# Layer 0 of an expert lookup gathers 8 KB pairs of rows for four ranks of 32 tokens

## The chip, the cores and the metric

The kernel runs on one core of a Trainium2 chip. The metric is the device time of one execution in microseconds (us); lower is better. The core has TensorE (PE, with its weight loads as PEld), VectorE (DVE), ScalarE (ACT), GpSimd (POOL) and SyncE (SP), and 16 DMA engines that serve them. The kernel is written by hand in Bass: each engine has its own list of instructions, runs it in order, and waits on semaphores.

## The reference

Two model blocks follow one another on 256 tokens of width 1024, all in float32. The first block has two layers; each mixes tokens (attention, Fourier and pooling branches, a gated sum) and then looks up experts. Layer 0 does this for two streams, x (called x0 in the kernel) and a context (c0); layer 1 only for x (x1). The change is in the lookup of layer 0, cut here to what matters:

```python
def _peer(h, w_pq, peer_keys, peer_down, peer_up):
    ...                                            # scores of 8 heads against two sets of 128 keys
    top_s, pos = lax.top_k(cand, PEER_TOPK)        # 16 experts per head and token: 128 per token
    eidx = jnp.take_along_axis(cidx, pos, axis=-1)
    gate = jax.nn.softmax(top_s, axis=-1)
    ...
        a = jnp.einsum("tkd,td->tk", peer_down[ee], hh)   # one dot product per token and expert
        act = gg * jax.nn.gelu(a)
        return jnp.einsum("tk,tkd->td", act, peer_up[ee]) # weighted sum of rows of 1024
```

Each token takes 128 rows of `peer_down` and 128 rows of `peer_up` (16384 x 1024 each, 4 KB a row). For 256 tokens and two streams that is 131,072 rows of 4 KB, or 537 MB, in layer 0. The second block (feed-forward, convolution, attention) isn't touched.

## The kernel before

A stream's lookup runs in two halves of 128 tokens (t = 0, 1), one token on each partition. The four halves of layer 0 (x0 t 0, x0 t 1, c0 t 0, c0 t 1) follow one another; then come the two of x1 after some 150 us of other work. The i-th of a token's 128 experts is its rank i.

**Layer 0 before.** A half has 16 groups of 8 ranks (`GROUPS`, `GROUP`). `rows` has eight places of 4 KB per partition.

- POOL gathers with an indirect DMA (L2813) one row of 4 KB for each of 128 tokens, first the 8 down rows of a group, then the 8 up rows of the group before it, always into the same eight places. A place is free once its one user is done with it: VectorE for a down row, TensorE for an up row.
- VectorE (L2323) multiplies a down row with the token's h, which lies in PSUM (`h_ps`), and sums it: one number per token. After eight of these it makes the first part of the gelu for all eight (L2329, L2331), ScalarE does the tanh (L1794), VectorE finishes it and multiplies by the gate (L2337, L2340), and spreads the result with a mask (L2347).
- The up rows are gathered in another layout: four ranks of 32 tokens. TensorE moves the eight activations over to it with small matmuls (L1196), ScalarE builds weights of 128x32 from them (L1790), and TensorE adds the weighted rows to PSUM (L1209), two matmul calls of 512 columns per gather, into two of the four quarters of 32 partitions. A call shows as two records in the trace.
- `tokens` (L1752, ScalarE) copies h of 128 tokens into `h_ps` once per half.

**Layer 1 (x1), which the change leaves as it is.** Down and up rows lie side by side in one table `peer1`, so POOL gathers rows of 8 KB (L2859), 256 times, into eight places of 8 KB (`both`: four in `rows`, three in `kvmem`, one in `h[1]`). A place is held until TensorE has added its up half (L1174, weights of 128x128). VectorE makes the gelu for every two gathers (L2289 to L2300), and waits in it for ScalarE's tanh.

**The work beside the gathers.** The other stages of the kernel are laid by hand beside the gathers, in slots of four ranks, two slots to a group (`beside_x0`, `beside_c0`). Layer 0 has 128 such slots; 61 of them hold at least one weight chunk of up to 1 MB (64 chunks in all), and a stage with a chunk is 32 matmuls of 128x256 or their like on TensorE. `route` stages are VectorE's choice of the top 16 (halves 0 and 1 of each). SyncE loads a chunk into a ring of three as soon as the stage that used the place is done. In x0 and c0 TensorE runs the stages of the first slot of a group, then the up rows of the group before, then the stages of the second slot. In x1 TensorE does at each slot: the stages, then the up rows of the last gather of the slot before and of the first three of this slot.

`JOINED` names the halves whose gathers follow the half before without a gap; the sum of a half is then taken up by VectorE some gathers into the next.

Of the kernel before, what the change touches and what calls it, by code (L numbers as in the profile page):

```python
# [13 lines left out]
P = 128  # L14
D = 1024
# [4 lines left out]
H = 8  # L20
# [30 lines left out]
SUM_AT = 6  # L51
# [43 lines left out]

def scoring(r):

    return [[("take", r)], [("pq", r, 0)], [("pq", r, 1)], routes(r, 0, (0, 8))[0:4], [("pq", r, 2)]]
# [21 lines left out]
def begin(r, slots):  # L120

    slots[0] += [("pq", r, 3)] + ([("moved", r, 0, 8), ("pq", r, 4)] if r == "x0" else []) + routes(r, 0, (1,))
    slots[1] += [("pq", r, 5 if r == "x0" else 4)] + routes(r, 0, (9,))[0:2]
    slots[2] += routes(r, 0, (9,))[2:]
    for n, c in ((2, 6), (3, 7), (4, 8)) if r == "x0" else ((3, 5), (5, 6), (7, 7), (9, 8)):
        slots[n].append(("pq", r, c))
    ranks = routes(r, 0, RANKS[0][4:])
    spread(slots, ranks, ((2, 1), (3, 1), (4, 2), (5, 2), (6, 2), (7, 1), (8, 1), (9, 1), (10, 1), (11, 1), (12, 2), (13, 1)))


def during(r, slots):

    out = []
    for t in range(TT):
        n, mine = 0, slots[t * 2 * GROUPS:(t + 1) * 2 * GROUPS]
        while n < GROUPS:
            m = n + 1
            if r != "x1" and not mine[2 * n] and not mine[2 * n + 1]:
                while m < GROUPS and not mine[2 * m] and not mine[2 * m + 1]:
                    m += 1  # L140
            out.append(("gather", r, t, n, m, mine[2 * n], mine[2 * n + 1]))
            n = m
# [275 lines left out]
STAGES = [st for e in ORDER for st in (e[5] + e[6] if e[0] == "gather" else [e])]  # L418
# [41 lines left out]
def build(nc, A, out):  # L460
# [19 lines left out]
    with ctx:  # L480
# [13 lines left out]
        kT = kvmem[:, 0:H * 2 * TOK].rearrange("p (h n) -> p h n", h=H)  # L494
# [25 lines left out]
        act_masked = sb("act_masked", [P, QUADS * GROUP])  # L520
        act_moved = sb("act_moved", [P, GROUP])
# [52 lines left out]
        def gate_at(run, dp, j):  # L574
# [4 lines left out]
            if run == "c0":  # L579
                n = 3 * dp + j  # L580
                if n < 2:
                    return h[0][:, 0, n * 512:(n + 1) * 512]
                if n in (2, 11):
                    return zA[n // 11].rearrange("p t n -> p (t n)")[:, 0:512]
                if n < 7:
                    return kT[:, 2 * (n - 3):2 * (n - 2), TOK:2 * TOK]
                return vv[:, n - 5, :] if n < 9 else h[0][:, 1, (n - 9) * 512:(n - 8) * 512]
# [11 lines left out]
        both += [kvmem[:, n * 2 * D:(n + 1) * 2 * D] for n in range(3)] + [h[1][:, :, :].rearrange("p t n -> p (t n)")]  # L599
        at[0] = 0  # L600
# [16 lines left out]
        kT2 = kT[:, :, 0:TOK]  # L617
        qT2 = kT[:, :, TOK:2 * TOK]
# [24 lines left out]
        ROT_GATHER = [0, 1, 2]  # L643
        MOVE = 3
# [11 lines left out]
        row_in = [sem(f"row_in{n}") for n in range(GROUP)]  # L656
# [5 lines left out]
        down_done, upp_done, h_copied = sem("down_done"), sem("upp_done"), sem("h_copied")  # L662
        gelu_step, gelu_in, gelu_th, act_ready, diag_ready = (sem(n) for n in (
            "gelu_step", "gelu_in", "gelu_th", "act_ready", "diag_ready"))
# [3 lines left out]
        act_made, act_sent, act_copied = sem("act_made"), sem("act_sent"), sem("act_copied")  # L668
# [69 lines left out]
        def is_group(n, which):  # L738

            return isinstance(n, int) and n == which  # L740

        def groups(eng, n0, n1, body):

            lo, hi = max(n0, 2), min(n1, GROUPS - 1)
            for n in range(n0, min(n1, 2)):
                body(n)
            if hi - lo > 1:
                with eng.Fori(lo, hi) as n:
                    body(n)
            elif hi - lo == 1:  # L750
                body(lo)
            if n1 == GROUPS and n0 < GROUPS:
                body(GROUPS - 1)
# [5 lines left out]
        def _(pe):  # L759
# [259 lines left out]
            def att(run, i):  # L1019
# [10 lines left out]
                if i < H and nk == 2:  # L1030
                    b = job(("s", run, i))
                    for t in range(TT):
                        last = pe.matmul(b[:, t * TOK:(t + 1) * TOK], qT[0:QK, i, t * P:(t + 1) * P], kT[0:QK, i, 0:TOK], start=True, stop=True)
                    ended(last, ("s", run, i))
                elif i < H:
                    for t in range(TT):
                        key = ("s", run, i, t)
                        ended(pe.matmul(job(key)[:, 0:nk * P], qT[0:QK, i, t * P:(t + 1) * P], kT[0:QK, i, 0:nk * P], start=True, stop=True), key)
# [108 lines left out]
            def moved(run, t, k):  # L1147
# [4 lines left out]
                for i in range(QUADS):  # L1152
                    last = pe.matmul(b[QUAD * i:QUAD * (i + 1), 0:n], quad_id, eq[:, n * i:n * (i + 1)],
                                     start=True, stop=True, tile_position=(0, QUAD * i), skip_group_check=True)
                ended(last, ("ix", (run, t, k)))

            def take(run):
                for b in [MOVE] + TAKEN:
# [19 lines left out]
            def gather(run, t, n0, n1, beside_a, beside_b):  # L1178

                G = GATHER_NO[run, t]  # L1180
                if run == "x1":
                    for part_, stages in enumerate((beside_a, beside_b)):
# [5 lines left out]
                    if i == 2 * PAIRS - 2:  # L1188
                        both_ups(i + 1)
                    return  # L1190

                def move(g, G=G):

                    pe.wait_ge(act_ready, g + (GROUPS * G + 1))
                    for i in range(QUADS):
                        ins = pe.matmul(ps[QUAD * i:QUAD * (i + 1), MOVE, 0:GROUP], quad_id, act_masked[:, GROUP * i:GROUP * (i + 1)],  # L1196
                                        start=True, stop=True, tile_position=(0, QUAD * i), skip_group_check=True)
                    ins.then_inc(act_sent, 1)

                def up(g, first=False, last=False, G=G):  # L1200
                    pos_ = 31 if last and G + 1 not in JOINED else 2 * g + 2
                    if first and G:
                        pe.wait_ge(sum_read, G)
                    for j in range(GROUP):
                        pe.wait_ge(row_in[j], 16 * (32 * G + 1) + 16 * pos_)
                        pe.wait_ge(diag_ready, 8 * g + (P * G + j + 1))
                        for half in range(2):
                            qd = QUAD * ((j + 2 * half) % QUADS)
                            ins = pe.matmul(ps[qd:qd + QUAD, UPB + half, :], quad_w[:, j, :], rows[:, j, half * 512:(half + 1) * 512],  # L1209
                                            start=(first and j < QUADS), stop=(last and j >= GROUP - QUADS), tile_position=(0, qd), skip_group_check=True)  # L1210
                        ins.then_inc(upp_done, 1)

                if n0 <= 1 < n1 and G == 0:
                    taken(pe, run, [MOVE] + TAKEN[0:2])

                def group(n, stages_a=()):
                    if not is_group(n, 0):
                        move(n - 1)
                        run_stages(stages_a)
                        up(n - 1, first=is_group(n, 1))  # L1220
                    elif G in JOINED:
                        move(GROUPS - 1, G - 1)
                        run_stages(stages_a)
                        up(GROUPS - 1, last=True, G=G - 1)
                    else:
# [1752 lines left out]
```

## Time and profile before

| | |
|---|---|
| median of 3 runs | 3824.97 us (3817.31 to 3825.6) |
| the profiled execution, its own time | 3830.48 us |
| its span, first to last instruction | 3828.6 us |
| TensorE, VectorE busy | 3067.8 us (80%), 2452.6 us (64%) |
| GpSimd, ScalarE busy | 1228.8 us (32%), 970.8 us (25%) |
| layer 0's gathers, first and last issue | 374.4 and 1880.5 us |
| x1's gathers, first and last issue | 2036.2 and 2707.5 us |
| mean rate of all DMA | 302 GB/s |

Shares are of the span and are averages over stages with different limits. The profile also gives, for any stretch, what each engine was busy, the clock granted to TensorE and what the DMA engines moved.

### The profile page before, as it was taken

Reading aid. Unit: us, or ns where it says so; the run is one execution under the profiler, and the core shown is the slowest. Engines: PE = TensorE matmul, PEld = TensorE weight load, DVE = VectorE, ACT = ScalarE, POOL = GpSimd, SP = SyncE. Lnnn points to the kernel's source line nnn. Section 1 sums busy time; section 2 is a strip of 40 time slices with the busy share of each in tenths; the row PEclk is TensorE's granted clock in tenths of the full one; section 3 lists DMA queues with packets and bytes.
Section 4 is the critical chain, followed back from the end, with each engine's and each line's share of the span. In section 5 each row is a group of like instructions: output and inputs, shape, how many; then the busy total and the mean of one; then the engine's idle time right before and its main releaser. Section 6 shows DMA issues by size and latency. Waiting matters only on the chain.

```text
span 3828.6 us, 42583 instructions
## 1 busy us (share of the span) xinstructions
PE 3067.8 (80%) x15018; PEld 1930.0 (50%) x15018; DVE 2452.6 (64%) x5511; ACT 970.8 (25%) x2143; POOL 1228.8 (32%) x1309
## 2 busy tenths in 40 slices
PE   5999776778775775676688877778798889999899
PEld 2587532233341231222256423333597789897798
DVE  2444888565569787545455887876665866565564
ACT  2332111120111111111131111112233543334433
POOL 0000566665567666666402334333100000000000
PEclk8999888888897887888889999989999989999999
DMA  7665999999999999999717999999654145454354
GB/s 294 254 238 208 385 409 393 394 394 380 378 411 391 411 405 393 410 409 409 312 61 320 390 407 418 411 412 412 247 182 164 63 147 195 160 193 165 131 176 154
DMA packets 237314, 1156.88 MB, mean 302 GB/s; under 512 B 26961, under 2 KB 27729, under 8 KB 165970
## 3 DMA queue, kind: packets, MB, share of 16 engines
q0 software_dynamic: 184320, 805.39, 52.5%
q1 hardware_dynamic: 52818, 349.25, 24.8%
q8 instruction: 98, 1.61, 0.2%
q14 instruction: 78, 0.64, 0.0%
HBM read 1153.49 MB, written 1.05 MB: 302 GB/s over the span
## 4 chain that ended last, share of the span: by engine, by line
PE 42%; DMA 26%; DVE 17%; POOL 7%; issue 5%; ACT 2%; SPq 0%; DVEq 0%; POOLq 0%; ACTq 0%
DMA rows<-in_peer_up,diag 13%; PE ps L1271 9%; PE ps L1272 9%; PE ps L1273 9%; POOL rows L2813 7%; DMA rows<-in_peer_down,idx 5%; PE ps L1174 4%; PE ps L1209 4%; DMA rows<-in_peer,idx 4%; DMA h_ctx<-in_peer,idx 3%; DVE rows L2323 3%; DVE shared L2556 1%; PE ps L882 1%; DVE rows L2289 1%; PE ps L1098 1%
## 5 line engine op out<-in xcount | busy, mean ns | idle before, releaser
L1209 PE MATMUL ps<-rows,diag 128*32 128x512 f32 x2048 | 588.3, 761 | 402.6 <-DMA rows<-in_peer_up,diag 396.9
L2323 DVE CUSTOM_DVE_ANT_0 rows<-rows,ps 128x1024 f32<-128x1024 f32 x512 | 614.9, 1220 | 348.5 <-DMA rows<-in_peer_down,idx 334.1
L2813 POOL DMA_INDIRECT rows<-in_peer_down,idx x512 | 486.9, 951 | 661.9 <-DVE gates L2276 373.9
L2813 POOL DMA_INDIRECT rows<-in_peer_up,diag x512 | 483.6, 944 | 248.6 <-DVE a L2323 136.9
L1209 PEld LDWEIGHTS ps<-rows,diag 128*32 128x32 f32 x2048 | 82.4, 121 | 868.5 <-DMA rows<-in_peer_up,diag 840.2
L1271 PE MATMUL ps<-hT_hi,w_hi 128*128 128x256 f32 x1792 | 509.8, 284 | 8.9 <-DVE hT_lo L2468 8.9
L1272 PE MATMUL ps<-hT_hi,w_lo 128*128 128x256 f32 x1792 | 511.8, 286 | 0.0
L1273 PE MATMUL ps<-hT_lo,w_hi 128*128 128x256 f32 x1792 | 510.5, 285 | 0.0
L2873 POOL TENSOR_TENSOR ss<-nwt,minus_half 128x1 f32<-128x1 f32 x24 | 13.2, 550 | 1102.0 <-DVE nwt L2008 1102.0
L1271 PEld LDWEIGHTS ps<-hT_hi,w_hi 128*128 128x128 f32 x1792 | 344.9, 192 | 14.4 <-issue 13.4
L2458 DVE TENSOR_TENSOR w_lo<-wring,w_hi 128x2048 fp32r<-128x2048 f32 x120 | 274.7, 2291 | 113.7 <-ACT w_hi L1851 112.4
L1273 PEld LDWEIGHTS ps<-hT_lo,w_hi 128*128 128x128 f32 x1792 | 344.0, 192 | 0.0
L1272 PEld LDWEIGHTS ps<-hT_hi,w_lo 128*128 128x128 f32 x1792 | 342.8, 191 | 0.1
L1174 PE MATMUL ps<-rows,diag 128*128 128x512 f32 x512 | 255.7, 651 | 85.9 <-ACT diag L1768 78.9
L1851 ACT ACTIVATE w_hi<-wring 128x2048 fp32r<-128x2048 f32 x120 | 229.2, 1911 | 118.4 <-DMA wring<-in_wdn 84.9
L2859 POOL DMA_INDIRECT rows<-in_peer,idx x128 | 122.8, 960 | 403.7 <-PE ps L1174 240.8
L1174 PE MATMUL ps<-kvmem,diag 128*128 128x512 f32 x384 | 189.6, 640 | 62.9 <-ACT diag L1768 62.8
L1174 PEld LDWEIGHTS ps<-rows,diag 128*128 128x128 f32 x512 | 101.9, 207 | 234.1 <-issue 117.1
L2289 DVE CUSTOM_DVE_ANT_0 rows<-rows,ps 128x1024 f32<-128x1024 f32 x128 | 153.9, 1219 | 70.3 <-DMA rows<-in_peer,idx 67.0
L1073 PE MATMUL ps<-hT,wring 128*128 128x256 f32 x768 | 175.4, 387 | 1.6 <-ACT hT L1530 0.9
L1125 PE MATMUL ps<-hT,wring 128*128 128x256 f32 x768 | 174.8, 387 | 1.9 <-ACT hT L1530 1.9
L1125 PEld LDWEIGHTS ps<-hT,wring 128*128 128x128 f32 x768 | 147.6, 194 | 31.9 <-issue 11.1
(342 smaller groups left out, 4784.0 us busy)
## 6 DMA issues: line engine op xcount, KB each, us to landing
wring<-in_wgu SPq DMA_DIRECT2D x66, 1024.0 KB, 4.9
wring<-in_wdn SPq DMA_DIRECT2D x33, 1024.0 KB, 4.9
wring<-in_wG SPq DMA_DIRECT2D x32, 1024.0 KB, 8.0
wring<-in_wmod SPq DMA_DIRECT2D x29, 1024.0 KB, 8.2
wring<-in_wpq SPq DMA_DIRECT2D x24, 1024.0 KB, 7.9
rows<-in_wgu SPq DMA_DIRECT2D x22, 1024.0 KB, 4.9
rows<-in_wmod SPq DMA_DIRECT2D x19, 1024.0 KB, 7.6
rows<-in_wdn SPq DMA_DIRECT2D x11, 1024.0 KB, 4.9
```

Of the source, the lines that this page charges most:

```text
L1073: last = pe.matmul(b[:, dt * TOK:(dt + 1) * TOK], w[:, k * 256 + dt * P:k * 256 + (dt + 1) * P], hT[:, k, :], start=(k == 0), stop=(k == K ...
L1125: last = pe.matmul(b[:, hp * TOK:(hp + 1) * TOK], w[:, k * 256 + hp * P:k * 256 + (hp + 1) * P], hT[:, k, :], start=(k == 0), stop=(k == K ...
L1174: ins = pe.matmul(ps[:, UPB + half, :], diag[:, s, :], both[s][:, D + half * 512:D + (half + 1) * 512], start=(first and j == 0), stop=(la ...
L1209: ins = pe.matmul(ps[qd:qd + QUAD, UPB + half, :], quad_w[:, j, :], rows[:, j, half * 512:(half + 1) * 512], start=(first and j < QUADS), ...
L1271: pe.matmul(out_, lh[l_at], rh[r_at], start=start, stop=False, skip_group_check=skip)
L1272: pe.matmul(out_, ll[l_at], rh[r_at], start=False, stop=False, skip_group_check=skip)
L1273: return pe.matmul(out_, lh[l_at], rl[r_at], start=False, stop=stop, skip_group_check=skip)
L1851: act.activation(W2_HI[c % SLOTS2], W2[c % SLOTS2], ACT.Copy).then_inc(hi_ready, 1)
L2289: dve.tensor_tensor_reduce(out=both[c][:, 0:D], in0=both[c][:, 0:D], in1=h_ps, scale=1.0, scalar=0.0, op0=ALU.mult, op1=ALU.add, accum_out ...
L2323: dve.tensor_tensor_reduce(out=rows[:, j, :], in0=rows[:, j, :], in1=h_ps, scale=1.0, scalar=0.0, op0=ALU.mult, op1=ALU.add, accum_out=a8[ ...
L2458: dve.tensor_tensor(W2_LO[c % SLOTS2], w, W2_HI[c % SLOTS2].bitcast(f32), ALU.subtract).then_inc(lo_ready, 1)
L2813: pool.indirect_dma_start(out=rows[:, j, :], out_offset=None, in_=table, in_offset=bass.IndirectOffsetOnAxis(ap=of[:, g * GROUP + j:g * GR ...
```

## The change

- **One table, rows of 8 KB.** `peer_down` and `peer_up` of layer 0 are joined into `peer0`. 512 gathers of 8 KB rows take the place of 1024 gathers of 4 KB rows; the bytes are the same.
- **One layout.** Down and up rows of a gather both stand in the layout of four ranks of 32 tokens: partition 32q+i holds rank q of the gather's four and token 32j+i. So the dot product needs h of the same 32 tokens in all four quarters. TensorE writes it to `h_ps` (`spread_h`, eight matmul calls of 128x32 weights and 512 columns) whenever the quarter j of tokens or the set of heads changes: 48 times. ScalarE's copy of h is gone in layer 0. h of the stream must stay in SBUF throughout, so the gates of c0 that lay in `h[0]` move to `h[1]`.
- **Gates are moved too.** VectorE masks the gates as well as the indices (12 times), TensorE moves both, ScalarE copies both out (`moved`). The moving of eight activations per group (L1196, L1785, L2347) is gone.
- **Five places.** Each of 8 KB per partition: the four in `rows`, and a fifth, which is `x[1]` up to gather 164 and then part of `kvmem`. `x[1]` is loaded again from `ctx` (1 MB) ahead of c0's `out` stages. A place is held from the issue of its gather until TensorE has added the up half. The keys in `kvmem` are laid out anew for this.
- **Gelu for every two gathers**, VectorE waiting in it for the tanh, as in x1.
- **Order.** TensorE at each slot: `spread_h` if the quarter changes, the stages, the up rows of the last gather of the slot before, those of the first three of this slot. VectorE: four gathers, then the stages. ScalarE: two pairs' weights, then the stages. The `moved` stage of x0's first ranks now stands behind the third `pq` stage, ahead of the first gather. The loops over groups are gone.

```diff
-SUM_AT = 6
+SPREAD_PLACES = 5
+LENT = 164
...
+def spread_gathers(t):
+
+    return [(TOP * h0 + QUADS * s + j, j, n) for n, (h0, h1) in enumerate(SETS[t]) for j in range(QUADS) for s in range(TOP * (h1 - h0) // QUADS)]
...
+def new_quarter(n):
+    return n % P == 0 or SPREADS[n][1:] != SPREADS[n - 1][1:]
...
+        lent = x[1][:, :, :].rearrange("p t n -> p (t n)"), kvmem[:, 0:2 * D]
...
+            def spread_h(n):
...
+                for half in range(2):
+                    for i in range(QUADS):
+                        qd = QUAD * i
+                        ins = pe.matmul(h_ps[qd:qd + QUAD, half * 512:(half + 1) * 512], one_of, h[RUNS[run][0]][:, t, half * 512:(half + 1) * 512],
+                                        start=True, stop=True, tile_position=(0, qd), skip_group_check=True)
+                ins.then_inc(h_spread, 1)
+
+            def spread_up(n):
...
+                pe.wait_ge(diag_ready, n + 1)
+                for half in range(2):
+                    qd = QUAD * ((j + 2 * half) % QUADS)
+                    ins = pe.matmul(ps[qd:qd + QUAD, UPB + half, :], quad_w[:, n % GROUP, :], spread_place(n)[:, D + half * 512:D + (half + 1) * 512],
+                                    start=(n == mine[0]), stop=(n == mine[-1]), tile_position=(0, qd), skip_group_check=True)
+                ins.then_inc(upp_done, 1)
...
+                    n = P * G + HALF * (2 * n0 + part_)
+                    if new_quarter(n):
+                        spread_h(n)
+                    if n and n % P == 0:
+                        spread_up(n - 1)
+                    run_stages(stages)
+                    if n % P:
+                        spread_up(n - 1)
+                    for k in range(n, n + HALF - 1):
+                        spread_up(k)
...
+            def spread_diags(i):
...
+                act.wait_ge(gelu_step, 4 * i + 2)
+                act.activation(th8[:, cols], g2[:, cols], ACT.Tanh, scale=GELU_C).then_inc(gelu_th, 1)
+                act.wait_ge(gelu_step, 4 * i + 4)
+                for k in range(c, c + PAIR):
+                    act.activation(quad_w[:, k, :], quad_id, ACT.Copy, scale=act8[:, k:k + 1]).then_inc(diag_ready, 1)
...
+            def spread_down(n):
...
+                dve.wait_ge(row_in[k], 16 * (n // SPREAD_PLACES + 1))
+                down = spread_place(n)[:, 0:D]
+                dve.tensor_tensor_reduce(out=down, in0=down, in1=h_ps, scale=1.0, scalar=0.0,
+                                         op0=ALU.mult, op1=ALU.add, accum_out=a8[:, c:c + 1]).then_inc(down_done, 1)
+                if n % PAIR != PAIR - 1:
+                    return
...
+                if name == "out" and args == ["c0", 0, 0]:
+                    sp.wait_ge(upp_done, LENT + 1)
+                    sp.dma_start(x[1][:, :, :], A["ctx"].rearrange("(t p) d -> p t d", p=P)).then_inc(ld_c, 16)
...
+                if n >= SPREAD_PLACES:
+                    pool.wait_ge(upp_done, n - SPREAD_PLACES + 1)
+                pool.indirect_dma_start(out=spread_place(n), out_offset=None, in_=A["peer0"],
+                                        in_offset=bass.IndirectOffsetOnAxis(ap=idx_moved[t][:, col:col + 1], axis=0)).then_inc(row_in[n % SPREAD_PLACES], 16)
```

## Rows read from the trace of the kernel before

**Rows 1.** The page: VectorE and TensorE over the span, and the DMA rate in 40 slices.
```profile
PE 3067.8 (80%) x15018; PEld 1930.0 (50%) x15018; DVE 2452.6 (64%) x5511; ACT 970.8 (25%) x2143; POOL 1228.8 (32%) x1309
...
GB/s 294 254 238 208 385 409 393 394 394 380 378 411 391 411 405 393 410 409 409 312 61 320 390 407 418 411 412 412 247 182 164 63 147 195 160 193 165 131 176 154
```

**Rows 2.** Layer 0's gathers by stretch: length, engines' busy us, clock, DMA share, GB/s.
```profile
374.00:1890.00 1516.00, 1080.81 (x4699) 457.76 (x4699) 1020.61 (x2554) 236.62 (x885) 970.53 (x1024) 0.84 1.00 397
...
1132.00:1510.00 378.00, 232.49 (x990) 74.92 (x986) 310.47 (x837) 57.04 (x223) 259.02 (x272) 0.79 1.01 400
1510.00:1890.00 380.00, 267.70 (x1100) 95.36 (x1096) 193.23 (x395) 54.64 (x209) 249.41 (x265) 0.84 1.02 406
```

**Rows 3.** Stretches of 25 us, same columns: layer 0 full; x1 full; x1 starved.
```profile
1600.00:1625.00 25.00, 18.02 (x64) 5.21 (x64) 12.12 (x28) 4.77 (x16) 14.98 (x17) 0.77 1.02 410
...
2686.00:2711.00 25.00, 18.59 (x42) 7.26 (x41) 15.63 (x41) 6.29 (x16) 9.38 (x11) 1.00 1.01 422
2086.00:2111.00 25.00, 25.00 (x88) 15.90 (x87) 17.82 (x59) 4.79 (x14) 8.40 (x9) 1.00 0.77 302
```

**Rows 4.** GpSimd's DMA queue, and issue to landing in layer 0, then in x1.
```profile
q0 software_dynamic: 184320, 805.39, 52.5%
...
DMA to landing us min/median/max: 5.5/8.5/17.1
...
DMA to landing us min/median/max: 5.5/11.9/20.8
```

**Rows 5.** VectorE's groups in 374 to 1900 us: busy, mean ns, idle before.
```profile
L2323 DVE CUSTOM_DVE_ANT_0 rows<-rows,ps 128x1024 f32<-128x1024 f32 x512 | 614.9, 1220 | 348.5 <-DMA rows<-in_peer_down,idx 334.1 <-ACT ps L1752 0.5
...
L2347 DVE TENSOR_TENSOR act_masked<-act,quad 128x32 f32<-128x32 f32 x64 | 12.4, 194 | 2.2
```

**Rows 6.** VectorE in x1 in order of time: half a route, a pair, half a route.
```profile
2500.96 0.29 DVE L2223 MAX8 shared<-shared 128x8 f32<-128x128 f32 x1
...
2502.67 1.22 DVE L2289 CUSTOM_DVE_ANT_0 rows<-rows,ps 128x1024 f32<-128x1024 f32 x1
...
2505.97 1.21 DVE L2289 CUSTOM_DVE_ANT_0 rows<-rows,ps 128x1024 f32<-128x1024 f32 x1
...
2509.58 0.17 DVE L2237 CAST shared<-shared 128x32 f32<-128x32 uint32 x1
...
2512.62 1.22 DVE L2289 CUSTOM_DVE_ANT_0 kvmem<-kvmem,ps 128x1024 f32<-128x1024 f32 x1
```

**Rows 7.** In x1, from the second landing of a pair to TensorE's first matmul.
```profile
2661.02 1.22 DVE L2289 CUSTOM_DVE_ANT_0 h_ctx<-h_ctx,ps 128x1024 f32<-128x1024 f32 x1 [1.25 <-DMA h_ctx<-in_peer,idx]
...
2663.31 0.69 ACT L1768 ACTIVATE diag<-ident,act 128x128 f32<-128x128 f32 x2 [0.42 <-DVE act L2300]
...
2663.76 1.98 PE L1174 MATMUL ps<-kvmem,diag 128*128 128x512 f32 x4 [1.27 <-ACT diag L1768]
```

**Rows 8.** In x1, a stage with weights on TensorE, and GpSimd behind it.
```profile
2086.23 7.07 PE L1125 MATMUL ps<-hT,wring 128*128 128x256 f32 x32
2093.14 1.05 PE L1135 MATMUL ps<-keysT,shared 128*128 128x128 f32 x8
...
2086.67 0.93 POOL L2859 DMA_INDIRECT rows<-in_peer,idx  x1 [1.51 <-PE ps L1174]
2096.19 0.93 POOL L2859 DMA_INDIRECT rows<-in_peer,idx  x1 [8.59 <-PE ps L1174]
...
2101.71 1.22 DVE L2289 CUSTOM_DVE_ANT_0 rows<-rows,ps 128x1024 f32<-128x1024 f32 x1 [2.87 <-DMA rows<-in_peer,idx]
```

**Rows 9.** Eight gathers' up rows on TensorE back to back; one gather's up rows alone.
```profile
980.89 3.64 PE L1209 MATMUL ps<-rows,diag 128*32 128x512 f32 x32
...
1199.91 1.05 PE L1209 MATMUL ps<-rows,diag 128*32 128x512 f32 x4 [0.21 <-DMA rows<-in_peer_up,diag]
```

**Rows 10.** The first gather of layer 0, and TensorE behind the third pq stage.
```profile
374.37 1.12 POOL L2813 DMA_INDIRECT rows<-in_peer_down,idx  x1 [373.93 <-DVE gates L2276]
...
375.18 1.05 PE L1135 MATMUL ps<-keysT,shared 128*128 128x128 f32 x8
```

More of the change, by code:

```diff
@@ L134, in during @@
     for t in range(TT):
[L135 to L142, printed above, removed]
+        mine = slots[t * 2 * GROUPS:(t + 1) * 2 * GROUPS]
+        for n in range(GROUPS):
+            out.append(("gather", r, t, n, mine[2 * n], mine[2 * n + 1]))
         if (r, t) == ("x1", 0):
@@ L736, in pT_of, with spread_place @@
             return (pT, pT_odd)[hh % 2] if nk == 4 else pT[:, 2 * (hh % 2):2 * (hh % 2) + 2, :]
[L738 to L753, printed above, removed]
+        def spread_place(n):
+            k = n % SPREAD_PLACES
+            return both[k] if k < HALF else lent[n > LENT]
         block = ctx.enter_context(nc.Block())
@@ L1200, in up @@
[L1200 to L1225, printed above, removed]
-                        run_stages(stages_a)
@@ L1228, in gather @@
-                if beside_a or beside_b:
-                    group(n0, beside_a)
-                else:
-                    groups(pe, n0, n1, group)
-                run_stages(beside_b)
-                if n1 == GROUPS and G + 1 not in JOINED:
-                    move(GROUPS - 1)
-                    up(GROUPS - 1, last=True)
+                        if i == 2 * PAIRS - 2:
+                            both_ups(i + 1)
+                        continue
+                    n = P * G + HALF * (2 * n0 + part_)
@@ L2278, in route @@
                 at_mark(dve, "route", run, no)
+                if run != "x1":
+                    masked(gates[t], 512).then_inc(mark["sent"], 1)
             def both_downs(t, n):
@@ L2349, in group @@
-                def group(n, stages_a=(), stages_b=()):
-                    first = is_group(n, 0)
-                    down(n, first)
-                    run_stages(stages_a)
-                    act_of(n, first)
-                    run_stages(stages_b)
-                if beside_a or beside_b:
-                    group(n0, beside_a, beside_b)
-                else:
-                    groups(dve, n0, n1, group)
+                    else:
+                        n = P * G + HALF * (2 * n0 + part_)
+                        for k in range(n, n + HALF):
+                            spread_down(k)
@@ L2361, in weighted_sum @@
+                    run_stages(stages)
             def weighted_sum(run, half):
@@ L2860, in gather_both @@
                                             in_offset=bass.IndirectOffsetOnAxis(ap=idx[t][:, k:k + 1], axis=0)).then_inc(both_in[c], 16)
-            for run, t in GATHERS:
-                if run != "x1":
-                    gather(run, t)
+            for n in range(len(SPREADS)):
+                gather_spread(n)
             pool.wait_ge(upp_done, 4 * P)
```

257 lines of the change are left out of this document (102 added, 155 removed).

## The prediction

> **What bounds the kernel now.** I read the page first. VectorE is busy 64% and TensorE 80% over the whole span, but the DMA line stands at 380 to 411 GB/s from the fifth slice to the nineteenth [rows 1]: that is layer 0's lookup, and there neither engine is the limit. The stretches show it: from 374 to 1890 us the DMA engines are busy to 1.00 and move 397 GB/s, 1516 x 397 = 602 MB [rows 2]. In a quiet piece of it the rate is 410, and x1, with rows of 8 KB, reaches 422 [rows 3]. At 410 the 602 MB would take 1468 us, so the stretch loses only 48 us against its own best rate. After it come the attention of x1, x1's gathers and the second block, which the change leaves alone. So the change is worth what it does to these 1516 us.
>
> **What the larger rows give.** The bytes stay, since 1024 gathers of 512 KB become 512 of 1 MB. At 421.5 GB/s (x1's 422, half a unit down) the 602 MB take 1428 us, and the reload of `x[1]`, 1.05 MB, 2.5 us: 1430 us. That is 38 us below the 1468 of 4 KB rows, and 86 below the stretch as it is. The Trainium skill, "DMA: Bandwidth & Descriptors", section "Where 436 GB/s comes from", puts a ceiling of 435 GB/s on this path; by that rule no row size could bring these bytes below 1384 us, and the trace agrees in that nothing here passes 422.
>
> **GpSimd's cost goes, and it was free.** 512 instructions of 0.94 us fall away, but GpSimd was never the limit: it issues in 970 of 1516 us [rows 2] and waits for places.
>
> **VectorE.** Before: 512 dot products are 614.9 us, five small operations for each of 64 groups some 0.17 to 0.19 us each, 56 in all [rows 5]. The rest of its 1020.6 us [rows 2], 349 us, is routes and the other streams' work, and stays. After: a pair takes 2505.97 - 2502.67 = 3.30 us in x1, the wait for ScalarE's tanh in it [rows 6]; the code of a pair is the same, so 256 x 3.30 = 845 us. The sum is 1194 us, plus 12 masks of gates of up to 0.35 us, 4 us: 79% of 1516, 84% of 1430. On average that fits. It doesn't fit slot by slot. A slot of four gathers takes the DMA 4 x 1.049 MB / 421.5 = 9.95 us, with a weight chunk 12.44. VectorE takes 6.60 us and the slot's routes: half 0 is two top-16 rounds of 2502.67 - 2500.96 = 1.71 us, so 3.42, half 1 is 2512.62 - 2509.58 = 3.04 [rows 6]. Two halves make 13.1 us. The order has 13 slots with two halves and no chunk (13 x 3.1 = 41 us) and some eight with both (6 us over): **+47 us** in which the DMA waits for VectorE.
>
> **TensorE and the places.** This is the step I trust most to cost time. Before, an up row waits in its place for TensorE alone, a down row for VectorE alone, and the next rows land meanwhile. After, a place is held through dot product, gelu, weights, TensorE's stage, up rows, and then the next gather's latency. Take the last gather of a slot and call its landing 0. Down, gelu and weights until TensorE can start: 2663.76 - 2661.02 = 2.74 us [rows 7]. TensorE first does the up rows of its partner, 3.64 / 8 = 0.46 [rows 9]; then, in program order, the next slot's stage, 7.07 if it has a chunk [rows 8]; then this gather's up rows, 1.05 [rows 9]. Then GpSimd may issue, and the row lands no sooner than 5.5 us later, the shortest of 256 [rows 4]. Sum: 16.8 us. In that time the DMA has only the four other places and one chunk to move, so for its steady pace the fifth landing after 0 should come at 5 x 2.49 + 2.49 = 14.9. The excess is 1.9 us. x1 shows just this, with eight places: GpSimd issues at 2086.67, stands 8.59 us behind TensorE's stage until 2096.19, the row lands for 2101.71, and the rate in that piece is 302 GB/s [rows 3, 8].
>
> Where the quarter changes, TensorE first writes h: 16 records at the pace of 32 in 3.64 us, 1.82 us [rows 9] (bounds: 1.8 if four quarters run at once, as there; 4 x 1.82 = 7.3 if they ran one after another). I take 1.8, as shape and quarters are those of the row. The excess is then 3.7 us.
>
> A slot with a chunk and none in the next slot pays it in full: the order has 40, of them 21 at a change of quarter: 19 x 1.9 + 21 x 3.7 = 114 us. Chunks in both slots give the DMA 24.9 us of work against 16.8 + 3 x 2.49 = 24.3, so these 21 pay only at their 7 changes, 1.2 each: 8. Sum **+122 us**. Seventeen of the 40 lie where VectorE binds as well (x0's and c0's routes); I take back 25 us for what would be paid twice.
>
> **Small parts.** The first gather now waits for the `moved` stage, which stands behind the third `pq` stage on TensorE. That ends in the records of 375.18 us; with two small evacuations the first issue comes some 3 us after the old 374.37 [rows 10]: **+3**. ScalarE has no load to speak of (236.6 of 1516 us [rows 2]); leaving out its copies of h is worth nothing. SyncE waits for up rows of gather 164 ahead of the reload; the chunks queued behind it are for slots at 180 and later, so it costs nothing, or a few us if TensorE is late. Of the 48 us lost before, most are VectorE's and TensorE's beside c0's attention and projections; I carry **10 us** over, the rest being in the terms above.
>
> **Sum.** 1430 + 47 + 122 - 25 + 3 + 10 = 1587 us against 1516: **+71 us**. The profiled execution was 3830.5 us (span 3828.6), so it would be 3902; the median lies 5.5 us below it, 3825 + 71 = **3896 us**.
>
> **The rivals.**
>
> *The places suffice; the rate decides.* The chain above is a worst case per slot. On average a place may be away 5 x 1516 / 512 = 14.8 us at the old pace, 14.0 at 1430. Issue to landing 5.5, the partner 1.2, the way to TensorE and through it some 4 make 10.7; if the stages in between add under 3.3 us, the DMA never runs dry. Then the gain is the rate's 38 us: 3787 us. It decides at a mean hold below 8.5 us after landing. For it speaks that x1 is full most of the time; against it that x1 has eight places and runs dry even so [rows 3, 8], and that TensorE has 1081 us of work over 128 slots [rows 2], some 6 us of stages in each. Beside it: the same page of the Trainium skill, section "Anatomy of one DMA — SWDGE (gpsimd) path", gives each gather a fixed 2.0 us beside its bytes. By that rule half as many gathers would spare 512 x 2.0 = 1024 us; the trace doesn't agree, since gathers overlap in the queue and 410 against 422 GB/s is all that shows.
>
> *Only VectorE binds.* Without the term of the places: 1430 + 47 + 3 + 36 of the old losses = 1516, no change: 3825 us. For it speaks that from 1132 to 1510 VectorE has 310.5 us [rows 2], and its 136 gathers there get dearer by 1.65 - 1.33 = 0.32 us each (1.22 and an eighth of a group's gelu before): 354 of 378, and of 359 at the new rate.
>
> *Writing h is dear.* At 7.3 us the 48 changes cost 5.5 us more each, 264 in all, half of it hidden where VectorE has a route to do anyway: +130 to +264 on the forecast, 4030 us and more.
>
> **Chances.** The forecast's mechanism 0.50, the rate's 0.18, VectorE alone 0.22 (of it 0.04 faster, 0.08 no change, 0.10 slower), h dear or a wait that I don't see 0.10. Within 0.2% (7.6 us) is what a measurement of this kernel can't tell from no change. Faster 0.22, same 0.08, slower 0.70. The forecast's own range: without the shared 25 us and with all of the old 48 it would be 3960; with half of the chain's cost 3840. The whole range reaches from the edge of the rate's rival to just short of dear h: 3795 to 3990.
>
> **What would show it.** Packets on GpSimd's queue: 184320 for 1280 gathers, 144 each [rows 4], so 110592 for 768. Quiet pieces of layer 0 at 421 GB/s, and others at 300 to 380 that begin with a stage of 7 us on TensorE, GpSimd idle for TensorE's up rows 4 us and more at a time. VectorE waiting for rows less than the 334 us of before [rows 5] in the route stretches, and for TensorE's writing of h at changes of quarter. 256 pairs at 3.3 us. h written in about 1.8 us. The stretch from first to last issue about 1580 us long. It would be wrong if the issue to landing under five places is hidden by the others' transfers, if up rows get in between stages sooner than the order says, or if the stages with chunks are shorter than 7 us.

## The result and the profile after

The changed kernel takes 4208.8 us (median of 9 runs, 4196.0 to 4224.3) against 3822.1 before (10 runs beside them): ratio 1.101, 95% interval 1.0991 to 1.1029. It is slower, as forecast, but by 387 us and not by 71. The profiled execution's span is 4214.9 us where it was 3828.6, and the granted clock's mean is 0.877 where it was 0.900.

The page of the kernel after, its engines and the DMA rate in 40 slices, the same lines as [rows 1]:

```profile
PE 3220.5 (76%) x15370; PEld 1997.0 (47%) x15370; DVE 2568.6 (61%) x6215; ACT 1012.5 (24%) x2275; POOL 745.3 (18%) x797
...
GB/s 268 272 240 234 302 319 292 291 336 340 305 337 315 310 320 303 293 325 318 320 338 251 85 363 387 421 397 419 415 279 189 165 46 175 200 161 184 136 175 159
...
q0 software_dynamic: 110592, 805.36, 48.8%
```

The packets are the 110592 of 8 KB rows. Where layer 0 moved 380 to 411 GB/s, it now moves 291 to 340, with no full slice in all of layer 0; x1 behind it reaches 421, where it had 418. The stretches of the kernel after (length, busy us of PE, PEld, DVE, ACT, POOL, clock, DMA share, GB/s), to be held against [rows 2, 3]: layer 0's gathers, and the best of its pieces of 25 us.

```profile
378.00:2271.00 1893.00, 1235.11 (x4998) 527.04 (x4987) 1129.60 (x3242) 275.67 (x1007) 486.96 (x512) 0.80 0.83 316
...
830.00:855.00 25.00, 18.19 (x66) 9.04 (x66) 9.60 (x25) 4.15 (x14) 5.56 (x7) 0.86 1.01 421
```

Nearly the whole loss is here: 1893 us where it was 1516, +377 of the 386 between the two profiled executions. (The first gather starts 4.3 us later, and from layer 0's last to x1's first it is 5.6 us more; x1's gathers themselves take 670 us and took 671.) The DMA is busy to 0.83 instead of 1.00, VectorE 60% and TensorE 65%: over the stretch nothing is full. The waits say what each stands for (who waited, for whom, us in total, times, longest):

```profile
POOL rows L2793 <- PE ps L1201: 1073.7, 274, 20.1
...
DVE rows L2304 <- DMA rows<-in_peer,diag: 425.2, 273, 11.0
...
POOL kvmem L2793 <- PE ps L1201: 181.6, 48, 13.2
...
DVE kvmem L2304 <- DMA kvmem<-in_peer,diag: 99.5, 46, 11.1
POOL x_ctx L2793 <- PE ps L1201: 98.7, 21, 19.3
```

That is a ring. GpSimd stands 1354 us for up rows on TensorE to give a place free; VectorE, which waited 334 us for rows before [rows 5], now waits 525 in these two rows, and 42 more for the rows in `x_ctx`. No engine is overloaded; each waits for the round trip of a place.

From the records of all 512 gathers I worked out the life of a place in layer 0, mean us of each step:

```
issue to landing 8.49 | landing to its dot product 1.08 | dot product to gelu's end 3.41 | weights 0.46
weights to first up row 3.11 | up rows 1.30 | to the next issue 0.71 | together 18.6
```

18.6 us for five places is 3.7 us a gather, and 511 x 3.70 = 1892 us: the stretch. (That five places, always in use, and the mean trip give the pace holds by construction; the finding is the length of the trip.) For a full DMA the trip had to be 14.0.

One trip in order of time, TensorE and then GpSimd, kernel after (start, duration, engine, what, idle before it and its releaser):

```profile
2009.39 1.07 PE L1201 MATMUL ps<-rows,diag 128*32 128x512 f32 x2 [1.36 <-ACT diag L1772]
2009.51 1.07 PE L1188 MATMUL ps<-h_ctx,ident 128*32 128x512 f32 x2
2010.25 1.07 PE L1201 MATMUL ps<-rows,diag 128*32 128x512 f32 x2
2010.37 3.81 PE L1188 MATMUL ps<-h_ctx,ident 128*32 128x512 f32 x14
2014.10 7.17 PE L1069 MATMUL ps<-hT,wring 128*128 128x256 f32 x32
...
2022.27 1.92 PE L1201 MATMUL ps<-rows,diag 128*32 128x512 f32 x12
...
2011.60 0.94 POOL L2793 DMA_INDIRECT rows<-in_peer,diag  x1 [2.34 <-PE ps L1201]
2023.60 0.94 POOL L2793 DMA_INDIRECT rows<-in_peer,diag  x1 [11.07 <-PE ps L1201]
2024.84 0.94 POOL L2793 DMA_INDIRECT rows<-in_peer,diag  x1 [0.30 <-issue]
2026.09 0.94 POOL L2793 DMA_INDIRECT rows<-in_peer,diag  x1 [0.30 <-PE ps L1201]
2027.33 1.94 POOL L2793 DMA_INDIRECT kvmem<-in_peer,diag  x1 [0.30 <-issue]
```

TensorE writes h (L1188), with the up rows of the gather before it running among these records (L1201), runs a stage of 7.17 us and then does the up rows of three gathers at once. GpSimd issues nothing for 11 us, and then four gathers in a bunch. From 2012 to 2024 us TensorE is busy throughout and the DMA moves 207 GB/s:

```profile
2012.00:2024.00 12.00, 12.00 (x60) 7.13 (x54) 6.08 (x16) 2.40 (x9) 0.93 (x2) 0.94 0.60 207
```

### The profile page after: what moved, and what is told of

Read it like the earlier page. It is cut to its first block, busy times and chain, and to the rows that moved or that the text cites. A ratio compares the mean times of both kernels' runs of the same rounds, so it can differ in the third digit from the quotient of the medians.

```text
span 4214.9 us, 43022 instructions
## 1 busy us (share of the span) xinstructions
PE 3220.5 (76%) x15370; PEld 1997.0 (47%) x15370; DVE 2568.6 (61%) x6215; ACT 1012.5 (24%) x2275; POOL 745.3 (18%) x797
## 3 DMA queue, kind: packets, MB, share of 16 engines
q0 software_dynamic: 110592, 805.36, 48.8%
HBM read 1154.53 MB, written 1.05 MB: 274 GB/s over the span
## 4 chain that ended last, share of the span: by engine, by line
PE 48%; DMA 26%; DVE 17%; issue 3%; ACT 3%; POOL 2%; SPq 0%; DVEq 0%; POOLq 0%; ACTq 0%
DMA rows<-in_peer,diag 15%; PE ps L1265 8%; PE ps L1267 8%; PE ps L1266 8%; PE ps L1201 5%; PE ps L1069 4%; PE ps L1171 4%; DMA kvmem<-in_peer,diag 3%; DMA rows<-in_peer,idx 3%; DMA h_ctx<-in_peer,idx 3%; DVE rows L2304 3%; PE ps L1121 2%; POOL rows L2793 1%; PE ps L876 1%; DMA x_ctx<-in_peer,diag 1%
## 5 line engine op out<-in xcount | busy, mean ns | idle before, releaser
L1201 PE MATMUL ps<-rows,diag 128*32 128x512 f32 x1640 | 515.2, 758 | 456.5 <-ACT diag L1772 451.4
L2304 DVE CUSTOM_DVE_ANT_0 rows<-rows,ps 128x1024 f32<-128x1024 f32 x410 | 497.3, 1219 | 472.5 <-DMA rows<-in_peer,diag 425.2
L2793 POOL DMA_INDIRECT rows<-in_peer,diag x410 | 389.5, 950 | 1493.1 <-PE ps L1201 1073.7
L1201 PEld LDWEIGHTS ps<-rows,diag 128*32 128x32 f32 x1640 | 85.7, 124 | 810.2 <-ACT diag L1772 672.7
L1769 ACT ACTIVATE th<-g 128x2 f32<-128x2 f32 x256 | 52.0, 203 | 1485.2 <-DVE g L2313 1485.2
L2278 DVE CUSTOM_DVE_ANT_0 rows<-rows,ps 128x1024 f32<-128x1024 f32 x128 | 153.7, 1219 | 67.1 <-DMA rows<-in_peer,idx 63.6
L1069 PE MATMUL ps<-hT,wring 128*128 128x256 f32 x768 | 189.5, 409 | 0.0
L1069 PEld LDWEIGHTS ps<-hT,wring 128*128 128x128 f32 x768 | 156.5, 207 | 47.8 <-issue 24.3
L1121 PE MATMUL ps<-hT,wring 128*128 128x256 f32 x768 | 174.1, 386 | 1.0 <-ACT hT L1524 1.0
```

Source lines behind the costliest of these rows:

```text
L1069: last = pe.matmul(b[:, dt * TOK:(dt + 1) * TOK], w[:, k * 256 + dt * P:k * 256 + (dt + 1) * P], hT[:, k, :], start=(k == 0), stop=(k == K ...
L1121: last = pe.matmul(b[:, hp * TOK:(hp + 1) * TOK], w[:, k * 256 + hp * P:k * 256 + (hp + 1) * P], hT[:, k, :], start=(k == 0), stop=(k == K ...
L1201: ins = pe.matmul(ps[qd:qd + QUAD, UPB + half, :], quad_w[:, n % GROUP, :], spread_place(n)[:, D + half * 512:D + (half + 1) * 512], start ...
L2278: dve.tensor_tensor_reduce(out=both[c][:, 0:D], in0=both[c][:, 0:D], in1=h_ps, scale=1.0, scalar=0.0, op0=ALU.mult, op1=ALU.add, accum_out ...
L2304: dve.tensor_tensor_reduce(out=down, in0=down, in1=h_ps, scale=1.0, scalar=0.0, op0=ALU.mult, op1=ALU.add, accum_out=a8[:, c:c + 1]).then_ ...
L2793: pool.indirect_dma_start(out=spread_place(n), out_offset=None, in_=A["peer0"], in_offset=bass.IndirectOffsetOnAxis(ap=idx_moved[t][:, col ...
```

## The experiments

Four theories of the loss. P: the mean hold of a place over the number of places sets the time. L: 8 KB rows in the layout of four ranks are slow by themselves. C or V: the engines' work for a gather (C), or VectorE's alone (V), is the bound. H: the 48 writings of h are. Differences below are between medians; by the ratios to the kernel before, which ran beside each, the gains are up to 8 us smaller. Code is cut to what matters; "..." marks what is left out.

**Two more places, in part of layer 0.** The K and V buffers are free between c0's gates and x1's keys.

```diff
+EXTRA = (184, 359)
...
+        free = list(range(BASE_PLACES)) + ([5, 6] if EXTRA[0] <= n < EXTRA[1] else [])
+        p = min(free, key=lambda m: last.get(m, -1))
...
-                c, k = n % GROUP, n % SPREAD_PLACES
+                c, k = n % GROUP, PLACE_OF[n][0]
```

> The changed kernel with seven places instead of five for layer 0's gathers 184 to 358: two more 8 KB places in the K and V buffers, which nothing uses in that part of the kernel. The computation is the same. Theory P (a place is held 18.6 us from its issue to the next issue into it, issue to landing 8.5 and after it 10.1, so five places allow a gather only each 3.7 us): over these 175 gathers the time falls from 3.66 us each towards 2.8 to 3.0, which is 115 to 150 us, so 4209 becomes 4060 to 4095; the landing gets longer (over 10 us) since more is in flight. Theory L (rows of 8 KB in the layout of four ranks move more slowly by themselves): no change, 4200 to 4220, and the granted clock and rate of that stretch as they were. Theory C (TensorE and VectorE's chain for a gather is itself 3.5 us or more of work): a gain of at most 25 us.

Measured: 4111.7 us, ratio 1.0773 (1.0738 to 1.0807) against 1.101: 97 us less, where 115 to 150 were expected. Gathers 184 to 358 took 3.16 us each where they had taken 3.65. The piece of this kernel with seven places:

```profile
1060.00:1610.00 550.00, 402.60 (x1736) 174.50 (x1735) 407.21 (x1216) 89.27 (x323) 166.03 (x175) 0.85 0.93 373
```

The same work of every engine as with five places, in 550 us instead of about 635, at 373 GB/s. L and C fall: rows and engines allow it. Of the 114 us between the two profiled executions these gathers make 86. Another 27 lie in gathers 0 to 183, where both kernels have the same five places; the granted clock there is 0.83 against 0.82, and what makes this part is not shown. The gain stays under what I gave, because the trip grew from 18.4 to 21.9 us: landing 8.2 to 10.1, and a landed row then waits 3.3 us for VectorE's dot product, which takes them in order.

**The up rows ahead of the stages.**

```diff
-                    if n and n % P == 0:
+                    if n:
                         spread_up(n - 1)
                     run_stages(stages)
-                    if n % P:
-                        spread_up(n - 1)
```

> The changed kernel with one step moved: in each slot TensorE does the up rows of gather n-1 before the slot's share of the stages, not after it. The computation is the same. Theory P with O (the up rows of a slot's first gather wait behind a stage of 7 us, in the mean 3.1 us from weights to up rows, and the place is held as long): the hold falls by up to 2.4 us, a fifth of it per gather, 0.3 to 0.48 us times 511: 150 to 245 us if nothing takes its place, and half of it, 60 to 120, if the stages then delay the next gather's weights instead. So 4209 becomes 3965 to 4150. Theory L: within 10 us of 4209.

Measured: 4121.9 us, ratio 1.0779 (1.0754 to 1.0805), 87 us less, inside what was expected of the second case. From weights to up rows it is 1.95 us instead of 3.11, but landing to dot product 1.55 instead of 1.08; the trip is 17.7 and a gather 3.53 us. So the stage ahead of the up rows does cost, and moving it gives back about a quarter of the loss (87 of 387 us), not all of it.

**h written four times instead of 48.**

```diff
 def new_quarter(n):
-    return n % P == 0 or SPREADS[n][1:] != SPREADS[n - 1][1:]
+    return n % P == 0
```

> The changed kernel with h written 4 times instead of 48 in layer 0, so it leaves out the rewriting, and the dot products of the other quarters use an old h. The 48 writings take TensorE 160.8 us in all. Theory H (they lie on the chain that holds the places, so most of their time shows): 44 fewer of 3.35 us is 147 us, of which 75 to 147 comes off: 4060 to 4135. Theory P with a place held by the mean chain, in which a writing delays only one slot of four gathers or so: 3.35 us of 10.7 gathers' time, shared over five places, 44 x 3.35 x (4 or 5 gathers held)/5 = 120 to 147 at most, and at least a third of that, 50. If writing h is hidden: within 10 us of 4209.

Measured: 4198.8 us, ratio 1.0996 (1.0972 to 1.102); the interval overlaps that of the changed kernel, so between nothing and some 20 us. Theory H falls, and so does the price I gave it. TensorE has 704 records fewer, but is busy for only 44 us less, 1191.1 instead of 1235.1. The stretch of this kernel:

```profile
376.00:2259.00 1883.00, 1191.07 (x4284) 506.27 (x4282) 1130.80 (x3242) 275.62 (x1007) 485.93 (x512) 0.77 0.84 318
```

Its up rows became slower. The same group, in the kernel after (first) and in this one (second), both within layer 0's gathers:

```profile
L1201 PE MATMUL ps<-rows,diag 128*32 128x512 f32 x1628 | 511.4, 758 | 447.5 <-ACT diag L1772 442.4 <-DVE mb L2339 4.8
```

```profile
L1201 PE MATMUL ps<-rows,diag 128*32 128x512 f32 x1626 | 537.1, 794 | 472.5 <-ACT diag L1772 467.6 <-DVE mb L2339 4.8
```

A record's mean went from 758 to 794 ns while the clock granted in the stretch fell from 0.80 to 0.77, and the trip shortened by 0.1 us only (18.59 to 18.49). Of the 44 us, 10 came off the stretch (1893 to 1883) and 34 came back as idle time of TensorE, most of it waiting for weights.

**x1's gathers in the kernel before, held to five places.** A test of P without any part of the change.

```diff
-                    if no >= GROUP:
-                        pool.wait_ge(both_up, no - GROUP + 1)
+                    if no >= 5:
+                        pool.wait_ge(both_up, no - 5 + 1)
```

> The kernel before, with x1's gathers of 8 KB rows held to five places where it has eight; nothing else is changed. In before, x1's gathers land 11.4 us after issue and hold a place 21.2 us with eight places. Theory P (five places of 8 KB do not carry the full rate whichever layer uses them): a place's hold with less in flight is 5.5 to 8.5 us to landing and about 9 behind it, 15 to 18 us, so a gather takes 3.0 to 3.5 us where it took 2.66: 3822 becomes 3900 to 4030. Theory L (the layout of layer 0, four ranks and a spread h, is what is slow, and not the number of places): 3815 to 3845.

Measured: 3997.8 us, ratio 1.0462 (1.0445 to 1.048): 178 us more from one number, as P had it, and L falls. x1's gathers in this kernel, and below them the same in the kernel before with eight places:

```profile
2036.00:2886.00 850.00, 590.90 (x1244) 253.50 (x1243) 528.67 (x1517) 130.46 (x414) 244.25 (x256) 0.88 0.87 323
```

```profile
2036.00:2708.00 672.00, 527.48 (x1231) 234.81 (x1229) 515.66 (x1506) 129.13 (x409) 244.28 (x256) 0.93 0.99 404
```

323 GB/s is what layer 0 has after the change (316). Issue to landing is 7.5 us in the mean instead of 11.4, behind the landing 9.3 instead of 9.8; the trip is 16.7 us, and 16.7 / 5 = 3.33 us a gather. This is the clearest of the runs: five places of 8 KB don't carry the DMA in x1 either, with other weights, no writing of h and another layout. How short the hold would have to be for five to do is the sum above, 14.0 us; no run came near it.

**Gelu for one gather at a time.** The change makes the gelu for two gathers at once, where the kernel before made it for eight; here it is made for each by itself.

```diff
...
-                if n % PAIR != PAIR - 1:
-                    return
-                i, t, (col, j, _) = n // PAIR, n // P % TT, SPREADS[n - 1]
-                cols = slice(c + 1 - PAIR, c + 1)
+                i, t, (col, j, _) = n, n // P % TT, SPREADS[n]
+                cols = slice(c, c + 1)
...
```

> The changed kernel with gelu for each gather by itself instead of for two at once: four small VectorE instructions, one tanh and one weight instruction per gather. The computation is the same. Theory P (the mean hold of a place sets the time): the first gather of a pair no longer waits for the landing and the dot products of the second, which is some 3 us of its 18.6 now (from down to act 3.4 in the mean over both), so the mean hold falls by about 1 to 1.5 us, 0.2 to 0.3 us per gather: 100 to 150 us less, 4060 to 4110. Against it, TensorE takes each slot's up rows in order behind a stage, so what a gather gains may be spent in that wait: then 0 to 50 less. Rival V (VectorE and ScalarE's small instructions for one gather, about 1.6 us twice instead of once, take the chain's place): 4209 to 4290, slower than with two at once.

Measured: 4122.1 us, ratio 1.0794 (1.0773 to 1.0815): 87 us less, a little short of the 100 to 150 of P and more than what the wait behind a stage was to leave, though VectorE's busy time in the stretch rose from 1129.6 to 1284.3 us:

```profile
377.00:2181.00 1804.00, 1238.00 (x4990) 502.07 (x4986) 1284.32 (x4258) 354.32 (x1261) 482.96 (x512) 0.79 0.84 332
```

More work and less time: from dot product to gelu's end a place is held 2.24 us instead of 3.41, and the trip is 17.7. The first of a pair no longer waits for the second; but landed rows wait longer for VectorE, 1.80 us instead of 1.08, which takes part of the gain. V falls for five places.

**Seven places and the up rows first.** Both edits above together.

> Seven places for gathers 184 to 358 and the up rows ahead of the stages together; the computation is the same. Alone they gave 97 and 87 us. Theory P: both act through hold divided by places; with seven places the 175 gathers took 3.16 us at a hold of 21.9, and 1.2 us less hold there is 0.17 us a gather, 30 us of those; the other 337 gathers gain as in the run of up rows first, 0.16 us each, 55. So 4209 - 97 - 85 = 4015 to 4045. If TensorE's work per slot has become the bound with seven places, up rows first gives nothing for them: 4050 to 4060.

Measured: 4032.1 us, ratio 1.0568 (1.055 to 1.0586): 177 us less, close to the sum of the two (97 and 87) and as P had it. The piece with seven places:

```profile
1031.00:1563.00 532.00, 401.14 (x1732) 172.50 (x1732) 406.58 (x1215) 89.52 (x323) 165.64 (x174) 0.86 0.95 386
```

3.06 us a gather and 0.95 of the DMA: over its whole layer 0 the kernel before took 1516 / 512 = 2.96 us for the same bytes. So with seven places the loss in these gathers is almost gone, and at the forecast's 1430 us, 2.79 a gather, about a tenth of their time is left for more places.

**Four places, the up rows first.** The edit of the second run, with `BASE_PLACES = 4`.

> The up rows ahead of the stages, with four places instead of five for the whole of layer 0; to be read against the run of up rows first with five places (4122). The computation is the same. Theory P: a place's hold of 17.7 us with five places falls to 16 to 17 since fewer are in flight (a gather issued with one ahead of it landed in 7.9, with two in 8.9), and 16 to 17 by four is 4.0 to 4.25 us a gather, where it was 3.53: 240 to 370 us more, 4360 to 4490. Theory L or C (rows or engine work are slow by themselves, whatever the places): within 60 us of 4122.

Measured: 4324.3 us, ratio 1.1315 (1.1296 to 1.1335), 202 us above five places: P's direction and order of size, less than the 240 to 370 that I gave, since the trip shrank further than I thought, to 15.7 us. Landing took 7.6 us, and landed rows were taken after 0.6 us instead of 1.6.

**Seven places, up rows first, gelu for one.** All three edits.

> All three together: seven places for gathers 184 to 358, up rows ahead of the stages, gelu for each gather by itself. The computation is the same. Theory P: the sum of the parts, less where two of them shorten the same wait: 3930 to 4000. If gelu for one costs more than it gives, above the run without it (4015 to 4060).

Measured: 4032.7 us, ratio 1.0552 (1.0532 to 1.0572): no better than without gelu for one, and above the 3930 to 4000 I gave to P. The parts don't add. With seven places a row now lies 7.0 us landed ahead of its dot product, and VectorE, which waits only 17 us for rows in these 562, is the engine in the way:

```profile
1031.00:1593.00 562.00, 418.86 (x1732) 168.27 (x1730) 455.32 (x1554) 116.06 (x409) 164.55 (x174) 0.83 0.92 365
```

455.3 us busy plus 47.4 in the wait for tanh is 503 of 562. There theory V holds: 3.23 us a gather, more than the 3.06 with gelu for two. With five places it depends on the part of layer 0: in the last 128 gathers gelu for one still gained (3.14 us a gather against 3.36), in the first 184 it gave nothing (3.56 in both kernels).

The law that the runs share, all numbers worked out from the records of the gathers named:

```
                            places  landing  behind it  trip   us a gather
up rows first, four            4      7.6       8.2     15.7      3.92
x1 of before, held to five     5      7.5       9.3     16.7      3.33
up rows first                  5      8.3       9.4     17.7      3.53
gelu for one                   5      8.8       9.0     17.7      3.53
the change                     5      8.5      10.1     18.6      3.70
seven and up rows, 184-358     7     10.5      10.9     21.4      3.06
x1 of before                   8     11.4       9.8     21.2      2.63
```

That a trip divided by the places is the time per gather holds by construction while all places are in use. What the table shows is that the trip gives way only partly: with fewer places landing shortens (11.4 to 7.5 us in x1, 8.3 to 7.6 with up rows first), but less than the place taken away costs.

## Why the prediction was off

**The bound, the direction and the place of the loss: right.** Layer 0's stretch has 377 of the 386 us, and the DMA is no longer full in it. That places held through TensorE's work are the cause was the forecast's mechanism too; its size was not.

**VectorE's sum: right in size.** 1194 + 4 us were forecast; busy 1129.6 us, with 68.5 in the wait for tanh, is 1198. The packets, and the first issue (378.7 us, +4.3 where +3 was given), were right or nearly so too. The +47 for route slots can't be seen by itself: VectorE waits for rows more than before, not less.

**The rate, 1430 us for the bytes: reached in one piece only.** One piece of 25 us has 421 GB/s (830 to 855 us); apart from it the best has 408, and the mean is 316. x1 still does 421, so the price per byte wasn't wrong, but it holds only with enough in flight. (A slip beside it: the prediction says that nothing in the kernel before passes 422; a piece of x1, 2161 to 2186 us, has 424. It changes no term.)

**The places, +122 us: this step failed.** The stretch is 1893 us where the sum said 1587. The 306 us that are missing belong here, by difference, since the amount of bytes, VectorE's work and the start came out as priced; they hold the lost rate too: some 430 us where 122 stood, three and a half times as much. I followed the last gather of a slot alone, gave it the shortest landing, 5.5 us, and took the other four places as always at hand for the DMA. Three things were wrong in that.

- *The landing.* In the mean it takes 8.49 us and in the median 8.2. The kernel before's median of 8.5 in layer 0 stands in [rows 4] beside the 5.5. A ring of places runs on the mean landing, not on the shortest.
- *The other places.* All five are held 18.6 us in the mean. Up rows in a slot are done together behind one stage, so places come free in bunches; the DMA runs low and then gets up to four gathers at once. Only 2.3 gathers are in flight in the mean.
- *The pair.* The first gather of a pair waits for the landing and the dot product of the second. I priced the pair as 3.30 us of VectorE and gave the hold of its first gather nothing; gelu for one at a time gives 87 us.

The stage behind which the up rows stand, the core of my term, gives 87 us when it is put behind them. That this is near 122 says little for the sum, which started from a landing of 5.5 us that the gathers don't have. It was one part of a ring of which I counted only that.

**The rival's own test was the better sum.** I wrote that the rival in which the rate decides holds at a mean hold under 8.5 us after landing, for a trip of 14.0. It is 10.1 after landing with 8.5 before it. With the median of [rows 4] instead of 5.5 even that rival's sum, 8.5 + 1.2 + 4 and the 3.3 of stages that it named as its limit, gives 17.0 us, 3.4 a gather and 1741 us: much nearer than my forecast, and slower than before without any chain at all.

**VectorE alone: false here, true with seven places.** In the gathers with seven places and gelu for one it binds at about 3.2 us a gather; with five places gelu for one takes 3.53 in the mean.

**Writing h: its duration was sized nearly right, its price wasn't.** I gave 1.8 us; the first one, with nothing of the gathers among its records, takes 1.92:

```profile
376.99 1.92 PE L1188 MATMUL ps<-h_in,ident 128*32 128x512 f32 x16
```

From first to last record the 48 add up to 160.8 us, 3.35 each in the mean (median 2.73, from 1.9 to 5.1); the dear rival said 7.3. Two things stretch them. In nearly all, up rows of the gather before run among the records, as in the trip above: 29 lie wholly at the higher of the two clock levels and take 2.70 in the mean, all but two of them 2.65 or more. The other 19 lie wholly or partly at the lower level, where a record takes 1062 ns instead of 590. So the 160.8 isn't time that the writings take for themselves: without their records TensorE's busy time would be 1135.8 us instead of 1235.1, 99 less. With 44 of them left out it fell by 44, since what remains ran slower at the lower clock (the up rows took 647 us instead of 617), and 34 of the 44 became waiting. That is why hardly anything shows of the 147 us that the 44 took from first to last record; the forecast charged 46 us for writings (21 x 1.8 + 7 x 1.2), more than the 0 to 20 that leaving out 44 of them gave.

**Left open.** Eight places throughout layer 0 weren't tried: there is memory for seven, and only in one part. So the 38 us that 8 KB rows could give with a full ring stand as an estimate. The best of the runs is still 210 us above the kernel before; that more places would bring this back is what the ring says, and no run shows it.

## What to carry to other kernels

Before two transfers are merged into one of twice the size, work out the ring: mean (never shortest) issue to landing, plus the mean of all that holds the buffer until the next issue, over the number of buffers, against the time that the bytes take. A buffer that is held through a second engine's work behind a stage is held for the stage too, and what pairs gathers for cheaper arithmetic makes the first wait for the second. Where no engine is full and each waits for the next one round, more buffers or a shorter hold pay (97 and 87 us here), and less work by itself doesn't: 704 records fewer gave next to nothing, and 155 us more of VectorE's work gained 87. But look again after each gain: with seven places that same step gave nothing more.

## What the chip showed that I had not expected

**A gather's landing grows with what is in flight beside it.** Over the 512 gathers of the changed kernel, mean issue to landing by how many were in flight at the issue:

```
in flight ahead      0     1     2     3     4
gathers             49    73   273    89    28
mean us            6.5   7.7   8.2  10.1  12.0
```

Weight chunks are part of it. Where no chunk was in flight during the landing, as far as the trace tells the chunks' landings, the means are 5.6, 6.7, 7.8, 9.5 and 11.6 us; one chunk adds about 1 us in the first four columns, and most of the 49 with nothing ahead had one. In x1 held to five places the first step is missing (6.3 us with none ahead, 6.2 with one, 7.7 with two). The trace's line for the 512 issues (shortest, median, longest), kernel after:

```profile
DMA to landing us min/median/max: 5.4/8.2/17.8
```

In x1 of the kernel before 4.3 gathers are in flight in the mean for 404 GB/s at a share of 0.99; with 2.3 in flight the share is 0.83 and the rate 316. By the Trainium skill, "DMA: Bandwidth & Descriptors", section "Anatomy of one DMA — SWDGE (gpsimd) path", one transfer takes a fixed 2.0 us and its bytes at 436 GB/s; by that rule an estimate for the 1.05 MB of a gather is 4.4 us. The trace lies above that: 5.4 at its shortest and 5.6 in the mean with nothing beside it, and the rule has no term for others in flight, with which the landing here doubles.

**A busy share isn't a rate.** 316 GB/s at 0.83 is 381 per full share, 323 at 0.87 is 371, while x1 before has 404 at 0.99, 408. A ring that runs dry loses some of the rate beside the idle time. Why isn't shown.

**Work left out, and a lower clock.** In layer 0 the clock granted was 0.80 after the change and 0.77 with h written four times; before it was 0.84. A gather's four up records take 1.05 us at the higher of the two clock levels and 1.92 at the lower, as these two of the kernel after show, 5 us apart:

```profile
1985.40 1.92 PE L1201 MATMUL ps<-rows,diag 128*32 128x512 f32 x4 [1.29 <-ACT diag L1772]
...
1990.26 1.05 PE L1201 MATMUL ps<-rows,diag 128*32 128x512 f32 x4
```

The first came after 1.29 us of idling, the second right behind other matmuls.
